# A hybrid attention and state-space layer on 8 cores: x transposed by the host, the state space in blocks of 8 tokens, attention in units of 1024 score columns

**Profile.** One profiled execution on the slowest core, in us unless ns is written; L12 is line 12 of the kernel. 1 busy time (PEld: TensorE's weight loads), 2 busy tenths in 40 slices (PEclk: granted clock), 3 DMA queues, 4 the chain that ended last, 5 costly groups with the idle time before them and its releaser, 6 DMA issues. The chain is left out here.

```text
span 5153.2 us, 82859 instructions; the slowest of 8 cores (5117.1 to 5153.2 us)
## 1 busy us (share of the span) xinstructions
PE 3540.0 (69%) x27979; PEld 2185.7 (42%) x28034; DVE 2306.8 (45%) x4836; ACT 1663.2 (32%) x3651; POOL 408.2 (8%) x435
## 2 busy tenths in 40 slices
PE   6979999984157877778402545444468888876398
PEld 4454444432156666666401434443123333335243
DVE  2011111000657777777823676767034444431065
ACT  1011000110034444444303666655145555531011
POOL 0000000000000000000000000000022222221022
PEclk8989999997578888888755666666555555555599
DMA  6644444541031111111197000000533232325653
GB/s 157 96 142 74 74 74 74 103 110 50 6 83 51 51 51 49 44 51 51 36 2 13 20 13 19 13 15 10 54 58 54 44 53 45 52 72 152 134 164 128
DMA packets 513896, 327.39 MB, mean 64 GB/s; under 512 B 440816, under 2 KB 467744, under 8 KB 497792
## 3 DMA queue, kind: packets, MB, share of 16 engines
q1 hardware_dynamic: 388448, 233.83, 22.3%
q0 software_dynamic: 120432, 73.57, 9.8%
q10 hardware_dynamic: 4608, 14.68, 1.1%
HBM read 298.40 MB, written 76.06 MB: 73 GB/s over the span
## 5 line engine op out<-in xcount | busy, mean ns | idle before, releaser
L334 PE MATMUL ps<-big 128*128 128x512 bf16 (+2 forms) x5279 | 1027.6, 354 | 27.1 <-DMA big<-w_in 23.1
L334 PEld LDWEIGHTS ps<-big 128*128 128x128 bf16 x5312 | 472.8, 98 | 581.5 <-issue 34.5
L831 ACT ACTIVATE big<-ps 128x512 bf16<-128x512 f32 x768 | 391.5, 615 | 433.8 <-PE ps L800 392.2
L371 ACT ACTIVATE big<-ps 128x512 bf16<-128x512 f32 (+2 forms) x264 | 149.2, 565 | 1058.7 <-PE ps L334 919.1
L373 DVE CAST big<-ps 128x512 bf16<-128x512 f32 (+1 forms) x177 | 122.1, 690 | 775.0 <-PE ps L334 635.6
L790 PE MATMUL ps<-big 128*128 128x128 bf16 x6144 | 386.8, 227 | 26.4 <-DMA big<-w_in 26.4
L790 PEld LDWEIGHTS ps<-big 128*128 128x128 bf16 x6144 | 378.2, 103 | 32.5 <-issue 26.7
L1526 ACT ACTIVATE big<-ps 128x256 bf16<-128x256 f32 x768 | 289.1, 384 | 293.0 <-PE ps L1495 191.4
L694 PE MATMUL ps<-big 128*128 128x1 bf16 x2048 | 134.6, 164 | 247.3 <-DVE big L683 180.8
L800 PE MATMUL ps<-big 128*128 128x256 bf16 x1536 | 272.8, 324 | 42.2 <-DVE big L819 30.7
L1545 DVE TENSOR_TENSOR big<-big 128x256 bf16<-128x256 bf16 x576 | 168.6, 294 | 291.8 <-ACT big L1526 288.5
(11 more groups left out here) (197 smaller groups left out, 5460.1 us busy)
## 6 DMA issues: line engine op xcount, KB each, us to landing
big<-xp SPq DMA_DIRECT2D x48, 1024.0 KB, 4.8
big<-xo SPq DMA_DIRECT2D x32, 1024.0 KB, 6.9
big<-w_in POOLq DMA_DIRECT2D x48, 512.0 KB, 7.1
big<-xh SPq DMA_DIRECT2D x16, 1024.0 KB, 6.5
y_o<-big POOLq DMA_DIRECT2D x16, 1024.0 KB, 4.1
big<-w_in POOLq DMA_DIRECT2D x6, 2048.0 KB, 28.2
big<-VS SPq DMA_DIRECT2D x48, 256.0 KB, 6.4
KT<-big SPq DMA_DIRECT2D x16, 512.0 KB, 3.4
```

The source lines that it names most:

```text
L334: inst = e.matmul(out, lhsT=lhsT, rhs=rhs, start=kt == 0, stop=kt == 15)
L831: e.activation(out=k.BU[a % 2][:, 2 * b:2 * b + 2, :], in_=banks[n % 5].rearrange("p (a b) -> p a b", a=2), func=AF.Copy).then_inc(q.bu_em ...
```

**Old kernel.**

| | us |
|---|---|
| median of 3 runs | 5176.88 (5149.5 to 5182.44) |
| span of the profiled execution | 5153.2 |
| projections | about 0 to 1220 |
| state-space tables and weights | about 1220 to 1440 |
| three chunks ahead | about 1440 to 2530 |
| tables and sample states | about 2530 to 2790 |
| own chunk, state space and GLU | about 2790 to 3590 |
| attention tables and first loads | about 3590 to 3720 |
| attention | about 3720 to 4580 |
| sample attention | about 4580 to 4800 |
| output projection and LayerNorm | about 4850 to 5153 |

**Task.**

```python
# SEQ 8192, BATCH 2, D_MODEL 2048, N_HEADS 16 x 64, SSM_GROUPS 64 x 16 channels, SSM_STATE 64
# DEC_BATCH 32 x DEC_SEQ 4 sample tokens against a cache of 2048 rows
def mixer_layer(x, attend, x0_re, x0_im, ...):
    h = jnp.einsum('bld,df->blf', x, w_in)
    q, k, v, g_attn, u, g_ssm = jnp.split(h, ...)             # six parts of 1024 columns
    attn = attend(heads(q), heads(k), heads(v))
    y, s_re, s_im = s5_ssm(u, x0_re, x0_im, ...)
    z = jax.nn.gelu(y)
    z = z * jax.nn.sigmoid(z @ w_glu + b_glu)
    branches = jnp.concatenate([attn * jax.nn.silu(g_attn), z * jax.nn.silu(g_ssm)], axis=-1)
    mix = jnp.einsum('blf,fd->bld', branches, w_out) + b_out
    return layer_norm(DN_ALPHA * x + mix, ln_g, ln_b), k, v, s_re, s_im

def s5_ssm(...):                                              # per group g: one 64-dim complex state
    # x_t = A x_(t-1) + B u_t   (A diagonal, associative_scan over positions)
    # y_t = Re(C x_t) + D u_t

def prompt_attention(q, k, v, rel_bias):                      # (window, dilation) = (128,1) (512,4) (2048,16)
    for win, dil in DILATED:                                  # each query sees 129 keys, dil apart
        o, l = band_dilated_attention(q, k, v, pattern_bias(rel_bias, dil, win // dil), dil, win // dil)
    # the three outputs are merged with weights proportional to their softmax denominators
```

**Patch.** The whole program is another one.

- The host hands x over transposed, in slabs [128, 16, 512] (512 tokens each), with the tokens of a chunk in an order by residue mod 16 (`PERM`), and all weights in the layout in which they are loaded. The loads are casts from float32 to bfloat16 on the GpSimd queue. No x is transposed on the chip.
- `proj_phase` makes u of all four chunks (16 slabs), and k and v of the halo; the state-space tables are worked out between its first 8 slabs on VectorE, ScalarE and GpSimd, and stored in HBM. Wk and Wv are loaded into the room of the table buffers once these are free. `own_phase` makes k, v, q and both gates (with SiLU) of the own chunk.
- `ssm_phase` folds 8 tokens into one step: a chunk is 256 steps for each group. The chunks ahead need one product-and-sum on VectorE for each group and half; the own chunk needs two products, a sum, `tensor_tensor_scan`, two products back, and three matmuls for y. Gelu is one activation, and the GLU is taken in slabs of 512 tokens, with tanh in place of sigmoid.
- `attn_phase` takes 12 units for each head, each of 1024 score columns in two PSUM banks: one exp and one product with the table for all of them. All three patterns are summed in four PSUM banks; the denominator comes out of 64 columns of ones in the values, and is inverted by Ln and Exp.
- `sample_attn_phase` loads cached keys transposed by the host, and w_out for the next stage. `out_phase` is nearly as before, without the load of w_out.

Cut to its core:

```diff
--- before.py
+++ after.py
...
-    inp("xo", [TC, D]); inp("xh", [TC, D]); inp("xp", [NPRE * TC, D]); inp("xs", [NS, D])
+    inp("xp", [8, 128, 16, 512]); inp("xh", [4, 128, 16, 512]); inp("xo", [4, 128, 16, 512]); inp("xst", [128, 16, NS])
...
-        proj_phase(k)
...
-        ssm_tables(k)
...
-        pre_phase(k)
...
-        own_tables(k)
-        own_phase(k)
...
-        attn_tables(k)
...
-        attn_phase(k)
...
-        sample_attn_phase(k)
...
-        out_phase(k)
+        k.ident = M.alloc(128)
...
+        for phase in PHASES:
+            phase(k)
...
+    units = [("par", 0)]
+    for q in range(8):
+        units += [("m", q), ("mt", q), ("c1", q), ("c2", q), ("kd", q), ("trig", q), ("ptrig", q), ("pmul", q)]
+    order, nu = [], 0
+    for s in range(16):
+        kind = "pre" if s < 8 else "halo" if s < 12 else "own"
+        for f in range(8):
+            order.append(("u", s, f))
+            if s < 8:
+                upto = len(units) if s == 7 and f == 7 else (len(units) * (8 * s + f + 1)) // 64
+                order += units[nu:upto]
+                nu = upto
+        if kind == "halo":
+            order += [("k", s, f) for f in range(8)]
+            order += [("v", s, i) for i in range(8)]
+    order.append(("us", 16, 0))
...
+                else:
+                    if kind == "u" and s == 0:
+                        e.wait_ge(wu_in[f], 16)
+                    for kt in range(16):
+                        if kind == "v":
+                            mm, half = divmod(f, 2)
+                            lhsT, rhs = slab[s][:, kt, mm * 128:(mm + 1) * 128], Wv[:, half, kt, :]
+                        else:
+                            lhsT, rhs = (Wu if kind == "u" else Wk)[:, f, kt, :], slab[s][:, kt, :]
+                        inst = e.matmul(ps, lhsT=lhsT, rhs=rhs, start=kt == 0, stop=kt == 15)
+                inst.then_inc(full, 1)
+                nb += 1
...
+    def load_slab(e, s):
+        src = din["xp"][s] if s < 8 else din["xh"][s - 8] if s < 12 else din["xo"][s - 12]
+        for p4 in range(4):
+            e.dma_start(out=slab[s][:, 4 * p4:4 * p4 + 4, :], in_=src[:, 4 * p4:4 * p4 + 4, :]).then_inc(x_in[s], 16)
+
+    def pool(_):
+        e = nc.gpsimd
+        load_slab(e, 0)
+        for f in range(8):
+            e.dma_start(out=Wu[:, f, :, :], in_=din["wu"][f]).then_inc(wu_in[f], 16)
+        load_slab(e, 1)
+        load_slab(e, 2)
...
+            if kind == "u" and it[2] == 7 and q + 3 < 12:
+                s = q + 3
+                e.wait_ge(full, index[("u" if q < 8 else "v", q, 7)] + 1)
+                load_slab(e, s)
+            if kind == "pmul" and q == 7:
+                e.wait_ge(t_out, 32)
+                for t in range(5):
+                    e.wait_ge(o_out[t], tot[t])
+                e.wait_ge(zero_out, 16 * 7)
+                e.wait_ge(sem("tab_pmul"), 8)
+                for f in range(8):
+                    e.dma_start(out=Wk[:, f, :, :], in_=din["wk"][f]).then_inc(wkv_in, 16)
+                for hf in range(2):
+                    e.dma_start(out=Wv[:, hf, :, :], in_=din["wv"][hf]).then_inc(wkv_in, 16)
...
+    fts = [("k", i) for i in range(8)] + [("q", i) for i in range(8)] + [("g", i) for i in range(8)] + [("gs", i) for i in range(8)]
+    hs_row = {"q": 0, "k": 8, "g": 16, "gs": 24}
+    order = []
+    for w in fts[:8]:
+        order += [("f", w, t) for t in range(5)]
+    for half in range(2):
+        order += [("v", half, t) for t in range(17)]
+    for w in fts[8:]:
+        order += [("f", w, t) for t in range(5)]
...
+                    if t < 4:
+                        inst = e.matmul(ps, lhsT=wt[n % 4][:, kt, :], rhs=xo[t][:, kt, :], start=kt == 0, stop=kt == 15)
+                    else:
+                        inst = e.matmul(ps[:, 0:NS], lhsT=wt[n % 4][:, kt, :], rhs=k.XTs[:, kt, :], start=kt == 0, stop=kt == 15)
...
+            if pr == 0:
+                e.wait_ge(u_in[t % 3], 128 * (t // 3 + 1))
+                e.wait_ge(tab_in[q % 2], tab_val(q, False))
+            if i >= 3:
+                e.wait_ge(pacc, 4 * (i - 2))
+            b0, b1 = banks[2 * (i % 3)], banks[2 * (i % 3) + 1]
+            for j in range(2):
+                g = 2 * pr + j
+                e.matmul(b0[:, 256 * j:256 * j + 256], lhsT=BP[q % 2][:, g, 0:128], rhs=U8[t % 3][:, g, :], start=True, stop=True)
+                inst = e.matmul(b1[:, 256 * j:256 * j + 256], lhsT=BP[q % 2][:, g, 64:192], rhs=U8[t % 3][:, g, :], start=True, stop=True)
+            inst.then_inc(vp, 1)
...
+                for a, (b, tb) in enumerate(((banks[2 * (i % 3)], TA), (banks[2 * (i % 3) + 1], TB))):
+                    if i >= 1:
+                        e.wait_ge(pacc, 4 * (i - 1) + 2 * j + a + 1)
+                    e.scalar_tensor_tensor(out=junk[2 * j + a], in0=b[:, 256 * j:256 * j + 256], scalar=1.0, in1=tb[q % 2][:, g, :],
+                                           op0=MUL, op1=MUL, accum_out=res[:, 8 * q + g, ch, a:a + 1]).then_inc(pacc, 1)
...
+                for j in range(2):
+                    g = 2 * pr + j
+                    o = ps[:, 256 * j:256 * j + 256]
+                    e.matmul(o.rearrange("p (i a) -> p a i", a=2), lhsT=TT[q % 2][:, g, :], rhs=U8[t % 3][:, g, :].rearrange("p (a i) -> p a i", a=2),
+                             start=True, stop=False, skip_group_check=True)
+                    e.matmul(o, lhsT=C1[q % 2][:, g, :], rhs=P1[n % 2][:, 256 * j:256 * j + 256], start=False, stop=False, skip_group_check=True)
+                    inst = e.matmul(o, lhsT=C2[q % 2][:, g, :], rhs=P2[n % 2][:, 256 * j:256 * j + 256], start=False, stop=True, skip_group_check=True)
...
+                    e.wait_ge(ds, i)
+                for o, v, tb in ((m1, v1, TA), (m2, v2, TB)):
+                    e.tensor_tensor(out=o.rearrange("p (g b) -> p g b", g=2), in0=v[i % 2].rearrange("p (g b) -> p g b", g=2),
+                                    in1=tb[q % 2][:, gs, :], op=MUL).then_inc(md, 1)
...
+                e.tensor_tensor(out=dd, in0=m1, in1=m2, op=ADD).then_inc(ds, 1)
...
+                for j in range(2):
+                    e.tensor_tensor_scan(out=WB[i % 2][:, j, 1:257], data0=P[:, 0, G + j:G + j + 1].to_broadcast([128, 256]),
+                                         data1=dd[:, 256 * j:256 * j + 256], initial=W0[:, G + j:G + j + 1], op0=MUL, op1=ADD).then_inc(scn, 1)
+                e.tensor_copy(out=WB[i % 2][:, :, 0], in_=W0[:, G:G + 2]).then_inc(scn, 1)
...
+UNITS = [(p, r) for r in range(4) for p in (1, 2)] + [(0, u) for u in range(4)]
...
+        ps = k.psum[:, 1024 * (n % 2):1024 * (n % 2) + 1024]
+        for s in range(4):
+            o = ps[:, 256 * s:256 * s + 256]
+            if pt == 2:
+
+                m, r16 = s, 4 * s + r
+                q = Q[:, (4 * r + MM[m]) * 128:(4 * r + MM[m]) * 128 + 128]
+                e.matmul(o[:, 0:128], lhsT=KO[t][:, r16:r16 + 127 * 16 + 1:16], rhs=q, start=True, stop=True)
+                inst = e.matmul(o[:, 128:256], lhsT=KH[t][:, 512 * r + m:512 * r + m + 127 * 4 + 1:4], rhs=q, start=True, stop=True)
...
+                    st = (s - 1) * 512 + r
+                    inst = e.matmul(o3, lhsT=KO[t][:, st:st + 127 * 4 + 1:4], rhs=q[:, :, 32 * (s - 1):32 * (s - 1) + 64], start=True, stop=True)
...
+                else:
+                    inst = e.matmul(o3, lhsT=KO[t][:, 128 * (sg - 1):128 * sg], rhs=q[:, :, 8 * (sg - 1):8 * (sg - 1) + 16], start=True, stop=True)
+        inst.then_inc(s_full, 1)
+
...
+            if pt == 2:
+                m, r16 = s, 4 * s + r
+                o = banks[4 + r][:, 128 * MM[m]:128 * MM[m] + 128]
+                e.matmul(o, lhsT=V16[t][:, 16 + r16, c0:c0 + 128], rhs=pv[:, 0:128], start=False, stop=False, skip_group_check=True)
+                inst = e.matmul(o, lhsT=V16[t][:, r16, c0:c0 + 128], rhs=pv[:, 128:256], start=False, stop=False, skip_group_check=True)
...
+                else:
+                    inst = e.matmul(o3[:, :, 32 * (s - 1):32 * (s - 1) + 64], lhsT=V4[t][:, 4 * s + r, c0:c0 + 128], rhs=p3, start=False, stop=False,
+                                    skip_group_check=True)
...
+                    else:
+                        inst = e.matmul(o3[:, :, 8 * (sg - 1):8 * (sg - 1) + 16], lhsT=V1[t][:, sg, c0:c0 + 128], rhs=p4[:, r4, :, :], start=False,
+                                        stop=sg == 15, skip_group_check=True)
...
+                e.activation(out=EB[n % 3], in_=k.psum[:, 1024 * (n % 2):1024 * (n % 2) + 1024], func=AF.Exp, scale=SCALE).then_inc(e_done, 1)
...
+        for n in range(total + 3):
+            if n < total:
+                h, u = divmod(n, NU)
+                pt, r = UNITS[u]
+                e.wait_ge(e_done, n + 1)
+                if n >= 3:
+                    e.wait_ge(v_full, n - 2)
+                tab = k.TT3[:, pt * 16 + h:pt * 16 + h + 1, :].to_broadcast([128, 4, 256])
```

(80 more changed lines are left out.)

2855 lines of the change are left out of this document (1376 added, 1479 removed).

**After the run.** Run time went down by 45.8%.

| | us | ratio to before |
|---|---|---|
| before | 5169.5 (5149.5 to 5182.44, 4 runs) | 1 |
| after | 2800.85 (2797.18 to 2868.83, 4 runs) | 0.5418, 95% interval 0.5401 to 0.5435 |

A forecast was written before the change was run, and what follows sets the result against it. The prediction took PE to bound the projections after the change. Its terms (proj_phase 780, own_phase 600, state space 430, tables 60, attention 480, sample attention 230, output 270) sum to 2850 us, with gaps 2930, range 2650 to 3330.

The forecast's parts named there:

- First stage, proj_phase, 780 us: proj_phase, bound by PE: 3072 matmuls 656 us, first load about 50, stall for Wk and Wv about 60; 780 us.
- worst case, The other side: Whole kernel: strided loads, half-clock PE and first-stage table chain double their stages or worse; 5220 us, slower given 0.02.
- own_phase 600 us: own_phase, bound by PE: 2560 matmuls 550 us, with its short ones and its start 600 us.
- State space 430 us: State space after: 384 VectorE product-sums 160 us, 32 steps 140 us; with the GLU and gaps 430 us.
- Tables of attention 60 us: Tables, listed between state space and attention: 60 us, given without a derivation.
- Attention 480 us: Attention: 192 units, exp about 1.08 us, but its chain with PE about 2.1 us; with the inversions 480 us.
- Sample attention 230 us: Sample attention: loading 46 MB takes 195 us at the rate of an earlier load, with its ends 230 us.
- Output 270 us: Output stage: 270 us, given without a derivation.
- 80 us for gaps: Between stages: gaps and latencies that can't be seen bring the sum from 2850 to 2930 us.
- the state space was limited by VectorE: State space before: VectorE busy 82 of each 100 us in the chunks ahead (1090 us), 73 in the own (800).

**Why the time came out near the forecast, and where the forecast was wrong.**

**The main cause.** The state space. Before, the chunks ahead and the own chunk worked token by token, and VectorE was busy 834 of 1100 us and 609 of 836 with products and evictions; with the tables and their waits all of it took 2395 us. After, with 8 tokens folded into one step, VectorE has 133 us for the chunks ahead and 176 for the own chunk with its GLU, and the stage takes 458 us. What it moved elsewhere has to be taken off: 1536 N=512 matmuls for u in the first stage (0.221 us each there, 340 us) and the table arithmetic there (129 us, measured by leaving it out). That leaves 2395 - 458 - 340 - 129 = 1468 us, 62% of the 2357 between the two profiled spans. 598 of them are the chunks ahead (1100 against 162 and 340), 540 the own chunk with its GLU (836 against 296), and 330 the tables, weights and waits between these stages (459 against 129). Runs of the kernel before bear out the first two in part: with four of the six VectorE operations of demodulation left out for each quarter, the stage of the chunks ahead fell from 1051 to 809 us, and with two thirds of the operations of demodulation and rotation in the own chunk out, that stage fell from 769 to 606. Behind VectorE the next engine was close each time (PE 732 of 809 us, ScalarE 485 of 606). The new form cuts these too, from 11,507 PE instructions in the chunks ahead to 386 and the 1536 for u, and from 518 us of ScalarE in the own chunk to 139. That part, and the 330 us, were read from the traces and not tried by themselves.

**The second cause.** Attention and its tables, 969 us to 364, so 605 us or 26%. Of the 521 us between 830 and 309 in attention itself, the switch between matmuls of 64 and of 128 rows is 116 us (the granted clock rose from 0.50 to 0.59 when it was taken away) and the normalisation behind each head 147 us, each measured by taking it away, and 252 together. Of the other 269 us, 198 are busy time of PE and 71 idle time. What changed there are the additions into SBUF that went into PSUM, fewer handovers, contiguous queries (by an estimate 59 us: 256 blocks of 0.66 us in place of 0.43) and the clock (0.61 to 0.86); their shares were not measured one by one. One part is excluded as a main one: with each exp cut into four narrow instructions, the new kernel takes 2805.85 us, 5 us more. The rest of the gain is 161 us in the projections proper (1220 us against 932 and 596, less the 340 and 129 moved there), 109 us in sample attention and 14 in the output.

**The forecast, term by term.** It was 2930 us, range 2650 to 3330; the time was 2801. Direction and range were right, but the first stage was 152 us too short in the forecast, and attention (171 us), sample attention (55) and the allowance for gaps (80) were too long. That these cancelled to some 130 us is luck.

- *First stage, proj_phase, 780 us: wrong, it took 932.* The forecast added up the matmuls (656), a first load (50) and a wait for the next weights (60). The matmuls took 680 us, the first load 28 and the wait for the weights 57. The matmuls were put at 0.213 us from a row in which 564 fill 100 us; 112 of these were short ones (128x16), and the 452 of N=512 took 0.219 each in that row, 0.221 here. What the sum left out is that the arithmetic for the tables stands in PE's own order of work, as transposes of the tables in eight places: PE waited 144 us for it, by 18 us on average and 46.8 at most, and did 21 us of short matmuls, and without that arithmetic the kernel takes 2671.6 us, 129 less. The forecast named this chain only in its worst case, where the whole stage would double. The program shows it before any run: 65 table units stand between the first 64 groups of matmuls.
- *own_phase 600 us: right.* 596, PE busy 574.62 of 575 us at full clock.
- *State space 430 us: nearly right.* 458. Two errors cancelled in it. The 384 product-sums were put at 0.42 us each, 160 us; one takes 0.421, but in a row they start every 0.344 us, and all of them took 133. The steps of the own chunk took 190 us where 140 were put, with 64 us of PE's waits for tables from HBM in them, and the GLU waited 41 us for its gate.
- *Tables of attention 60 us: right*, 55.
- *Attention 480 us: wrong, it took 309.* The exp was put at 1.08 us and took 1.02. The mistake is the chain: 2.1 us for each of 192 units, as if PE's work stood in line with ScalarE's, and the inversions on top. In the trace PE's next scores run under the exp, a unit takes 1.6 us with its share of the inversions in it, and ScalarE is busy 259 of 309 us. PE waited at the end of a head for 3.5 us, 15 times, and not for the whole of the inversion.
- *Sample attention 230 us: too long, it took 175.* 46 MB of float32 were put at the rate of a single load before (8.4 MB in 35.6 us, 236 GB/s), 195 us; from the first issue at 2361 to the last landing at about 2503 they took 142 us, 325 GB/s. The DMA share was 0.97 in that time, so the stage was rightly seen as bound by loads.
- *Output 270 us: right*, 271.
- *80 us for gaps: not needed as such*; the waits lay inside the stages.

**The other side.** That strided loads, half clock and the table chain would double the stages did not come: the table chain is in the trace with 129 us, and the clock was 0.89 in proj_phase, 1.00 in own_phase and 0.86 in attention. Half clock did come in the state space (0.54 and 0.59) and in sample attention (0.58), where PE was busy 92 of 139, 82 of 190 and 46 of 159 us and PE waited for VectorE, tables and loads; these stages took 458 and 175 us and did not double. The forecast's reading that the state space was limited by VectorE was right, and the host's transpose of x, which the change also brings, is worth nothing there: done alone for the chunks ahead it gives a ratio of 0.9983 to the kernel before (0.9908 to 1.0058).

**What to carry to other kernels.**

Where one engine does many wide operations for each small step of a recurrence, fold several steps into one before anything around it is tuned; and count what the engine next in line has, for it sets what the first cut can give (four of six VectorE operations left out gave 241 us of their 524 here). When arithmetic of another engine is put between the matmuls, compare its chain with the PE work beside it, unit by unit, and not with the whole stage: 144 us of waits arose in a stage whose VectorE was busy only 300 of 932 us. For a pipeline of two engines with two buffers between them, take the longer of the two times and not their sum, and add what stands between two passes: attention took 309 us, with ScalarE busy 259, PE 223, and 52 us of waits of PE at the ends of heads.

**What the runs showed of the hardware.**

- **A switch between matmuls of 64 and of 128 rows costs about 0.13 us** (at the lower level of the clock, 1.2 GHz). Starts of neighbours lie 0.24 us apart across the switch and 0.08 to 0.11 within one form; filled up with zero rows to 128, all lie 0.11 us apart, and a block of four matmuls takes 0.43 us and not 0.68. In the Trainium skill, "TensorEngine Tiling (Array Packing)", Tiling Modes, Key Properties, stands: "Changing tiling mode (not just tile) drains the TensorE". The trace agrees, if a matmul of 64 rows beside one of 128 is such a change of mode: the two forms together are slower here than the larger form alone.
- **A moving operand with a step is slower, and padding doesn't help it.** For dilation 16 the queries are read with a step of 32 bytes, and two score matmuls start 0.24 to 0.26 us apart, with 64 rows and with 128, where those of the other dilations (steps of 2 and 8 bytes) start 0.08 to 0.11 apart; in the new kernel, where queries lie contiguous and only the keys (the stationary side) have a step, the distance is 0.11 us. All of these at the lower level of the clock.
- **ScalarE hides a part of the fixed cost of instructions in a row.** An exp of 256 columns takes 0.384 us alone and about 0.30 in a row (0.291 in a longer row of 34), so a split of the 1.02 us exp into four costs about 0.18 us and not 0.5. The Trainium skill, "ScalarE: Activation LUTs", What ACT_TABLE_LOAD costs, says that back-to-back activations overlap by about 93 ns; 0.384 less 0.291 is 0.093 us.
- **Less PE work can come with a lower clock and more waiting, and no gain.** In the kernel before, with four of six VectorE operations of the chunks ahead left out, taking the transposes out as well brought PE from 11,380 instructions to 10,636, the granted clock from 1.00 to 0.90, PE's waits for VectorE from 17 to 71 us (of 700), and the stage from 809 to 815 us.
- **A product-sum on VectorE has a second instruction, which lies beside the next product-sum.** It reads out the sum in 0.084 us; the product-sums take 0.421 us each and start every 0.344 us, 133 us for 384 of them.
